# A decoder layer with 16384 gathered experts: block 0 ahead of block 1 in the first front, and a stream that is no longer parked in HBM

### Which function is being tuned?

```python
h = h + mixer_block(rmsnorm(h, g_mix), ...)          # latent attention (8 heads) and a short convolution, then w_o
h = h + memory_xattn(rmsnorm(h, g_x), ...)           # 4 heads over 256 memory tokens
q = (rmsnorm(h, g_ffn) @ w_pq)                       # 8 heads, two halves each
s = einsum('thcd,hcnd->thcn', q, sub_keys)           # 128 keys a half
# top 16 of each half, top 16 of their sums: 128 experts a token, gates = softmax
h = h + sum over the 128 experts of gelu(h_normed . u_expert) * gate * v_expert
out = rmsnorm(h, g_final)
```

### What was edited?

In the first front, block 0 is taken ahead of block 1 from the cross attention on. Its queries for heads 0 to 3 are made for one block at a time (`block_queries`, a new stage `pqb` in place of the first two `pq` jobs). DVE chooses head 0's experts ahead of block 1's cross output. Six units of row work go into the last two query jobs of this front, and the second front has six fewer (`oT` none, `ps` none). The eight cross chunks have a place of their own for this front (`folded`, over the row buffers) and are loaded ahead of w_o; so a gather into one of the first eight buffers waits for the last cross job that reads there. The stream stays in h: ACT copies a block to `acc_v` (`keep_h`), the first block of a group 8 pairs before its rows, the second at pair 16 of the first. x of the next group is loaded into `xs` ahead of the w_pq chunks, and once more into h in the next front, when both blocks have been copied. Only lines that differ stand here:

```diff
-FEWER = {"x": 3, "gc": 1, "hx": 1, "gb": 1, "wo": 1, "pT": 1, "nT": 2}
-ROOMS = [ROOM] + [dict((stage, n - (FEWER.get(stage, 0) if g == 1 else 0)) for stage, n in ROOM.items()) for g in range(1, NG)]
+FEWER = {"x": 3, "gc": 1, "hx": 1, "gb": 1, "wo": 1, "pT": 1, "nT": 2, "oT": 1, "ps": 1}
+FIRST_UNITS = 6
+ROOMS = [dict((stage, FIRST_UNITS // 2 if stage == "pq" else 0) for stage in ROOM)] + [dict((stage, n - (FEWER.get(stage, 0) if g == 1 else 0)) for stage, n in ROOM.items()) for g in range(1, NG)]
...
+        if g == 0:
+
+            for stage, at, who in (("hT", (0, 1, 2, 3), "A"), ("ca", (0, 2, 1), "A"), ("pT", (0, 1), "A"), ("cb", (0, 2), "D"),
+                                   ("ca", (3,), "A"), ("nT", (0, 1), "A"), ("pqb", (0,), "A"), ("ps", (0, 1), "A"),
+                                   ("pT", (2, 3), "A"), ("cb", (1, 3), "D"), ("nT", (2, 3), "A"), ("pqb", (1,), "A"),
+                                   ("ps", (4, 5), "A"), ("pq", (2, 3), "A"), ("ps", (2, 3, 6, 7), "A")):
+                some(stage, at, who)
+            continue
...
-            last += [JOB[g, stage, HB - 1]] * 2 + [JOB[g, stage, 2 * HB - 1]] * 2
-        last += [JOB[g, "pq", 1]] * 2 + [JOB[g, "ps", 4 * HB - 1]] + [JOB[g, "pq", 3]] * 2
+            if g == 0 and stage != "wo":
+                last += [JOB[g, "wo", 2 * HB - 1]] * 4
+            else:
+                last += [JOB[g, stage, HB - 1]] * 2 + [JOB[g, stage, 2 * HB - 1]] * 2
+        last += [JOB[g, "pq", 1] if g else JOB[g, "pqb", 1]] * 2 + [JOB[g, "ps", 4 * HB - 1]] + [JOB[g, "pq", 3]] * 2
...
+def early(g, c):
+
+    return g == 0 and C_A <= c < C_PQ
...
+        folded = at("folded", r0, [P, C_PQ - C_A, WCHUNK])
...
-                    if g == 0 and c == C_A:
-                        for s in range(2):
-                            sp.wait_ge(fold_stored[s], 16 * 2)
-                    if g == 0 and c == C_B:
-                        for s in range(2):
-                            sp.wait_ge(fold_stored[s], 16 * 4)
+                    if early(g, c):
+                        sp.dma_start(folded[:, c - C_A, 0:cols], src[k]).then_inc(folded_in[c - C_A], 16)
+                        continue
                     load_chunk(chunk_no(g, c), src[k], cols)
 
-            def load_x(g):
-                sp.dma_start(h[:], w["x"][g * GT:(g + 1) * GT, :].rearrange("(b p) d -> p b d", p=P)).then_inc(x_in, 16)
+            def load_x(g, dst, there):
+                sp.dma_start(dst[:], w["x"][g * GT:(g + 1) * GT, :].rearrange("(b p) d -> p b d", p=P)).then_inc(there, 16)
 
             def front(g):
                 loads(g, 0, C_HEAD)
                 if g:
+                    sp.wait_ge(h_set, g * HB)
+                    load_x(g, h, stream_in)
...
                         load_head(g, hd)
+                if g == 0:
+                    sp.wait_ge(sincos_set, 1)
+                    for s in range(2):
+                        sp.wait_ge(fold_stored[s], 16 * 4)
+                    loads(g, C_A, C_PQ)
                 loads(g, C_O, C_A)
                 filled(sp, g, "oT", HB - 1)
                 sp.dma_start(g_ffn[:], w["g_ffn"].to_broadcast([P, D])).then_inc(gffn_in, 16)
-                loads(g, C_A, CHUNKS)
-                sp.wait_ge(hn_set, (g + 1) * HB)
-                both = slice(g * HB, (g + 1) * HB)
-                sp.dma_start(h_park[both].rearrange("b p d -> p b d"), h[:]).then_inc(h_parked, 16)
+                if g:
+                    loads(g, C_A, C_PQ)
                 if g + 1 < NG:
-                    sp.wait_ge(h_parked, 16 * (g + 1))
-                    load_x(g + 1)
+                    load_x(g + 1, xs, x_in)
+                loads(g, C_PQ, CHUNKS)
...
-            for s in range(2):
-                pool.wait_ge(fold_stored[s], 16 * 4)
             for n in range(BLOCKS * EXPERTS):
                 b, k = n // EXPERTS, n % EXPERTS
                 if n % 2 == 0 and n // 2 in PART_AT:
                     pool.wait_ge(idx_set, PART_AT[n // 2] + 1)
                 m = n - RR
-                if m >= 0 and OWNED[m]:
+                if m < 0:
+                    filled(pool, 0, "ca" if n < C_B - C_A else "cb", 2 * HB - 1)
+                elif OWNED[m]:
                     pool.wait_ge(mm_set, OWN_BEFORE[m + 1])
-                elif m >= 0:
+                else:
                     pool.wait_ge(ax_set, ADDED_BEFORE[m + 1])
...
-            def load_h(b):
-
-                act.wait_ge(h_parked, 16 * (b // HB + 1))
+            def keep_h(b):
+
+                act.wait_ge(hn_set, b + 1)
                 if b >= 2:
                     act.wait_ge(out_stored[b % 2], 16 * (b // 2))
-                act.dma_start(acc_v[:, b % 2, :], h_park[b]).then_inc(h_in[b % 2], 16)
+                act.copy(acc_v[:, b % 2, :], h[:, b % HB, :]).then_inc(h_set, 1)
...
-                    if at_pair == BLOCK_PAIRS - 8 and b + 1 < BLOCKS:
-                        load_h(b + 1)
+                    if at_pair == (16 if (b + 1) % HB else BLOCK_PAIRS - 8) and b + 1 < BLOCKS:
+                        keep_h(b + 1)
...
-                    act.activation(junk[:], h[:, b, :], ACT.Square, accum_out=ss[:, b:b + 1])
+                    act.activation(junk[:], (xs if g else h)[:, b, :], ACT.Square, accum_out=ss[:, b:b + 1])
...
+
+                def block_queries_out(b):
+                    filled(act, g, "pqb", b)
+                    act.copy(T2[:, 0:4, tokens(b)], bank(g, "pqb", b).rearrange("p (m t) -> p m t", m=4)).then_inc(act_out, 1)
+
+                if g == 0:
+                    block_squares("wo", 0, 4, 12, XDIM, 2)
+                    for i in range(2):
+                        turned_out("hT", i, T)
+                    block_squares("wo", 1, 4, 12, XDIM, 2)
+                    for i in range(2, 4):
+                        turned_out("hT", i, T)
+                    for n, i in enumerate((0, 2, 1)):
+                        cross_exps(i, n)
+                    for i in range(2):
+                        turned_out("pT", i, T2)
+                    block_squares("cb", 0, 8, 16, 1.0, 0)
+                    cross_exps(3, 3)
+                    for i in range(2):
+                        turned_out("nT", i, T)
+                    block_queries_out(0)
+                    scores_out(0, 0)
+                    for i in range(2, 4):
+                        turned_out("pT", i, T2)
+                    block_squares("cb", 1, 8, 16, 1.0, 0)
+                    for i in range(2, 4):
+                        turned_out("nT", i, T)
+                    block_queries_out(1)
+                    scores_out(1, 0)
+                    for i in range(2, 4):
+                        take(work, ROOMS[g]["pq"])
+                        queries_out(i)
+                    for b in range(HB):
+                        scores_out(b, 1)
+                    return
...
-                    chunk_in(pe, chunk_no(g, c + q))
+                    weights_in(pe, g, c + q)
                     for k in range(4):
                         mm = pe.matmul(dst, src[:, 4 * q + k, tokens(b)],
-                                       chunk(chunk_no(g, c + q))[:, k * HALFC:(k + 1) * HALFC],
+                                       weights(g, c + q)[:, k * HALFC:(k + 1) * HALFC],
...
+                def block_queries(b):
+
+                    emptied(pe, g, "nT", 2 * b + 1)
+                    dst = open_bank(g, "pqb", b)
+                    for m in range(4):
+                        for q in range(2):
+                            chunk_in(pe, chunk_no(g, C_PQ + q))
+                            for k in range(4):
+                                mm = pe.matmul(dst[:, m * P:(m + 1) * P],
+                                               chunk(chunk_no(g, C_PQ + q))[:, k * HALFC + m * P:k * HALFC + (m + 1) * P],
+                                               T[:, 4 * q + k, tokens(b)], start=(q == 0 and k == 0), stop=(q == 1 and k == 3))
+                    mm.then_inc(bank_set, 1)
...
+                    chunk_in(pe, chunk_no(g, C_KEYS))
...
+                    banks = [open_bank(g, "ps", i + c) for c in range(2)]
+                    if g == 0 and j == 0:
+                        emptied(pe, g, "pqb", b)
+                    else:
+                        emptied(pe, g, "pq", 2 * j + 1)
...
+                if g == 0:
+                    for i in range(4):
+                        turn_stream(i)
+                    for i in (0, 2, 1):
+                        cross_scores(i)
+                    for i in range(2):
+                        turn_cross(i)
+                    for i in (0, 2):
+                        cross_out(i)
+                    cross_scores(3)
+                    for i in range(2):
+                        turn_normed(i)
+                    block_queries(0)
+                    scores(0, 0)
+                    for i in range(2, 4):
+                        turn_cross(i)
+                    for i in (1, 3):
+                        cross_out(i)
```

(44 more changed lines are left out.)

196 lines of the change are left out of this document (114 added, 82 removed).

### Where does the old version spend its time?

One profiled execution on the slowest core, in us unless ns is written; L12 is line 12 of the kernel. 1 busy time (PEld: TensorE's weight loads), 2 busy tenths in 40 slices (PEclk: granted clock), 3 DMA queues, 4 the chain that ended last, 5 costly groups with the idle time before them and its releaser, 6 DMA issues.

```text
span 3341.4 us, 29096 instructions
## 1 busy us (share of the span) xinstructions
PE 2690.4 (81%) x8088; PEld 1449.8 (43%) x8088; DVE 2216.9 (66%) x4746; ACT 1367.4 (41%) x3681; POOL 1217.3 (36%) x1051
## 2 busy tenths in 40 slices
PE   8988889878988798788888798698889766666666
PEld 7665456443435364453344454463335222222222
DVE  2021277796775868886774868886775877777765
ACT  1122133585433343673543343683533343333333
POOL 0000033443433334344444334343343444444543
PEclk9987999979999899899999899899999898899988
DMA  6422399999999999999999999999999999999998
GB/s 249 155 80 98 129 396 368 404 383 415 427 420 402 405 427 425 372 413 412 422 424 419 387 403 406 347 371 408 419 410 393 427 427 427 427 426 414 425 427 346
DMA packets 187459, 1247.42 MB, mean 373 GB/s; under 512 B 22049, under 2 KB 31265, under 8 KB 41377
## 3 DMA queue, kind: packets, MB, share of 16 engines
q0 software_dynamic: 147456, 1073.81, 78.0%
q1 hardware_dynamic: 36384, 154.98, 11.9%
q10 hardware_dynamic: 3456, 16.78, 1.2%
HBM read 1224.77 MB, written 20.71 MB: 373 GB/s over the span
## 4 chain that ended last, share of the span: by engine, by line
PE 38%; DMA 36%; DVE 11%; ACT 6%; issue 4%; POOL 3%; DVEq 2%; ACTq 1%; SPq 0%; POOLq 0%
DMA rows<-in_experts,idx 30%; PE ps L942 14%; PE ps L975 8%; PE ps L961 7%; DVE rows L1340 3%; POOL rows L642 3%; DVE acc_v L1351 2%; DMA wbuf<-in_w_conv 2%; PE ps L1000 2%; ACT L802 1%; DMA wbuf<-in_w_o 1%; PE ps L928 1%; DMA wbuf<-in_w_ckvr 1%; PE ps L1013 1%; PE ps L1018 1%
## 5 line engine op out<-in xcount | busy, mean ns | idle before, releaser
L642 POOL DMA_INDIRECT rows<-in_experts,idx x1024 | 1213.6, 1185 | 2099.8 <-PE ps L942 1104.7
L942 PE MATMUL ps<-rows,diag 128*128 128x512 f32 x2952 | 1516.6, 652 | 366.2 <-ACT diag L695 338.2
L1340 DVE CUSTOM_DVE_ANT_0 rows<-rows,hn 128x1024 f32<-128x1024 f32 x1024 | 1236.9, 1224 | 648.0 <-DMA rows<-in_experts,idx 631.7
L942 PEld LDWEIGHTS ps<-rows,diag 128*128 128x128 f32 x2952 | 585.6, 208 | 1138.1 <-ACT diag L695 549.2
L684 ACT ACTIVATE gelu<-dots 128x1 f32<-128x1 f32 x1024 | 206.7, 202 | 1397.3 <-DVE dots L1340 1381.9
L975 PE MATMUL ps<-T,wbuf 128*128 128x256 f32 x1600 | 390.3, 395 | 67.3 <-DMA wbuf<-in_w_conv 33.4
L975 PEld LDWEIGHTS ps<-T,wbuf 128*128 128x128 f32 x1600 | 313.0, 198 | 170.4 <-issue 51.0
L961 PE MATMUL ps<-wbuf,T 128*128 128x512 f32 x768 | 361.6, 610 | 19.3 <-ACT T L850 8.7
L1351 DVE SCALAR_TENSOR_TENSOR acc_v<-rows,weight,acc_v 128x1024 f32<-128x1024 f32 x286 | 366.7, 1282 | 0.6 <-ACT weight L688 0.6
L688 ACT ACTIVATE weight<-gelu,gate 128x1 f32<-128x1 f32 x1024 | 301.8, 295 | 75.2 <-DVE gate L1319 3.6
L695 ACT ACTIVATE diag<-ident,weight 128x128 f32<-128x128 f32 x738 | 296.4, 402 | 65.8 <-PE ps L942 4.2
(11 more groups left out here) (201 smaller groups left out, 1835.2 us busy)
## 6 DMA issues: line engine op xcount, KB each, us to landing
wbuf<-in_w_conv SPq DMA_DIRECT2D x24, 1024.0 KB, 9.2
wbuf<-in_w_o SPq DMA_DIRECT2D x16, 1024.0 KB, 9.2
wbuf<-cross_a SPq DMA_DIRECT2D x16, 1024.0 KB, 9.3
wbuf<-cross_b SPq DMA_DIRECT2D x16, 1024.0 KB, 9.2
wbuf<-in_w_pq SPq DMA_DIRECT2D x16, 1024.0 KB, 9.3
rows<-in_experts,idx POOLq DMA_INDIRECT x1024, 12.5
wbuf<-in_w_cq SPq DMA_DIRECT2D x8, 768.0 KB, 9.3
wbuf<-in_w_ckvr SPq DMA_DIRECT2D x8, 576.0 KB, 8.7
```

The source lines that it names most:

```text
L642: pool.indirect_dma_start(out=rows[n % RR][:], out_offset=None, in_=w["experts"][:, :], in_offset=bass.IndirectOffsetOnAxis(ap=idx[:, b % ...
L942: mm = pe.matmul(ps[:, 6 + half, :], diag[:, m % DIAGS, :], rows[n % RR][:, D + half * HALFC:D + (half + 1) * HALFC], start=(k == 0), stop ...
L1340: dve.tensor_tensor_reduce(out=rows[n % RR][:, 0:D], in0=rows[n % RR][:, 0:D], in1=hn[:, b % 3, :], scale=1.0, scalar=0.0, op0=ALU.mult, o ...
```

### How long did it take before?

| | |
|---|---|
| median of 3 runs | 3350.63 us (3347.19 to 3352.07) |
| the profiled execution | 3343.47 us, span 3341.4 us |
| PE busy | 2690.4 us (81%) |
| DVE busy | 2216.9 us (66%) |
| ACT busy | 1367.4 us (41%) |
| DMA | 1247.42 MB, 373 GB/s over the span |
| share of the gathers' queue | 78.0% of 16 DMA engines' span |

### What happened to the run time?

The edit hardly moved the run time (-0.43%).

Over five alternating runs each, the changed kernel took 3335.97 us in the median (3329.79 to 3341.59) and the kernel before 3350.63 (3342.17 to 3352.52): a ratio of 0.9957, 95% interval 0.9936 to 0.9978. That is 14.7 us faster, between 7 and 21. The forecast was 23.3 us (3327), with 3302 to 3350 as its range; "nothing moves" (3349) lies outside both intervals. The profiled execution after took 3334.8 us for a span of 3333.0.

A forecast was written before the change was run, and what follows sets the result against it. The kernel was taken as 420 us without rows, then a byte-bound stream. A remaining lead of 13.5 us plus 9.8 us of saved bytes made 23.3 us off, 3327 us against the median, range 3302 to 3350.

The forecast's parts named there:

- nothing moves: Whole kernel: early lead lost and the 4.2 MB hidden, PE the bound under the fronts; 3349 us, chance 0.11.
- What bounds the kernel: Whole kernel: 420 us without rows, then a stream of bytes at best 427 GB/s, 2.46 us a gather.
- Part 1: First front's new order: gather 1 at 386.4 in place of 420.2, 34 us earlier; gather 9 at 419.
- The last rival: First front: first product waits for the gates' exponentials on ACT, rows start at 412; no chance of its own.
- Part 2: Handover to the second front: PE begins 14 us later, stage c 12 us later; six units done leave 17.5 us lead.
- The slower rival: First front's last two w_pq chunks land late beside gathers, second front pays nothing back; 3364 us, chance 0.08.
- The table load: Square root table load on ACT: 1.28 us counted; with the skill page's drain, handover 1.4 us later, forecast 3328.4.
- Part 3: Second front, six units fewer at oT and ps: 25.5 of 29.5 us return, leaving a 13.5 us lead.
- Part 4: Stream kept on chip from 440 us on: 4.2 MB less traffic, 9.8 us at 427 GB/s if bytes bind.
- The likeliest case: Whole kernel: the forecast itself, 23.3 us faster, 3327 us, chance 0.52.
- the whole 34 us stay: Whole kernel: gather 1's full lead survives because the stream is bound by bytes; 3307 us, chance 0.14.
- The lead is lost in the second front: Second front: six units return only PE's time, which pays the 12 us; bytes remain; 3341 us, chance 0.15.

The follow-up runs named there:

- the stream alone: Kernel before, with h kept on chip and x loaded into xs in place of parking in HBM; order and units as before: 0.9981, then 0.9970.
- the order: Changed kernel with h stored to HBM and reloaded as before, new first-front order and moved units kept, against the kernel before: 0.9981, then 0.9980.
- the halved chunks: Changed kernel with the eight cross chunks of fronts two to four loaded at half width, against the kernel before: 0.9866, 3302.36 us.
- the eight copies: Changed kernel plus eight 1.05 MB copies of x to a spare tensor in the third front, against the kernel before: 1.0031, 3358.9 us.

### Why was the prediction right or wrong?

- **What bounds the kernel**: right. Added and removed bytes both move the end by their DMA time or a little more, under the fronts as well as in the tail.
- **Part 1**: right on gather 1 (386.4 us as forecast) and on the cost of 128 columns (the first block query took 7.4 us; forecast 7.0, upper bound 14.1). The second took 8.9. The last rival did not occur as it was told: the first product ran at 406.6 us and waited for no exponential. The gates' sum waited for the exponential until 413.1, and the second product stood behind it, but PE took its first row only at 421.1, without a wait, behind the w_pq chunk and 20 query matmuls. So the chunk and PE's order set gather 9, which came at 423.3 (forecast 419): 2.1 us because the two loads were issued at 407.6 in place of 405.5 (the second query), 2.2 because the landing took 7.1 us in place of 4.9, a figure read from a place where no gather ran. In two more executions of this code it took 6.7 and 5.8.
- **Part 2**: the lead at stage c was 17.5 us in the forecast and 13.2 in the trace (29.5 less 16.3). The later query jobs are not where it went, since PE reached the handover at 452.9 as forecast (452): 6 us had been allowed from the last query job to ACT's entry, and 3.3 were used. The term that was mis-sized is the 18 us from there to stage c. I had taken them from 20.4 by calling some of it startup of the first rows; it took 21.9, in all three executions of this code. PE has six rows in that stretch (24 matmuls on rows) and had five before. For the landing, the windows of the changed kernel show what the chunks met:

```profile
386.00:398.00 12.00, 6.79 (x20) 3.42 (x18) 4.22 (x16) 3.31 (x5) 8.30 (x8) 0.87 0.81 309
398.00:408.00 10.00, 8.89 (x65) 8.69 (x64) 8.39 (x40) 0.98 (x2) 0.00 (x0) 0.81 1.01 426
```

  12 us at 309 GB/s and 10 at 426 are 8.0 MB of the 8.4 of gathers 1 to 8, so the last of them was still moving when the chunks were issued; that is 1 of the 2.2 us. The slower rival had this mechanism, with 4 us, about twice its size, and it was wrong that nothing else would come back. The Trainium skill's page "DMA: Bandwidth & Descriptors", section "Queues, rings and completion order", has each DMA engine take turns between the queues that have work. The delay does not speak against this; no run here tells turns from a plain order of arrival.
- **The table load**: the trace decides against the drain. ACT's loads for the two roots of the new order:

```profile
392.85 1.28 ACT L685 ACT_TABLE_LOAD   x1
394.14 0.29 ACT L685 ACTIVATE std<-ss,eps 128x1 f32<-128x1 f32 x1
...
450.21 1.28 ACT L685 ACT_TABLE_LOAD   x1
451.50 0.30 ACT L685 ACTIVATE std<-ss,eps 128x2 f32<-128x2 f32 x1
```

  The square that each of them follows ends directly ahead, and the root starts 1.29 us after the load. The 1283 ns of the Trainium skill's page "ScalarE: Activation LUTs", section "What ACT_TABLE_LOAD costs", are there; its drain of 1380 ns is not, neither before nor behind the load.
- **Part 3**: right that most of the 29.5 us come back, and too large. From the start of stage c to the third front are 658.9 us before, 659.9 and 657.0 with the stream alone, and 636.0, 637.6 and 637.2 in three executions of the changed code: about 22 us back, 22.8 in the pair of profiled executions, where I took 25.5 (bounds 11 to 29.5). The two units at oT gave their 9.8 us in full: the stretch ahead of oT is about 10 us shorter. The four at ps gave 12 (oT to the third front: 324.4 us before, 311.8 to 312.1 after), and there the sentence at fault stands: "without four it needs 19.6 us less of DMA". It needs that much less, but PE could no longer make the DMAs' time pay; their share fell to 0.89. The same four units taken out at ca gave 18 to 20. I had also written that eight buffers cover a short stop of PE. They did (1.01 while PE waited for w_pq), but not the 30 us behind it, in which PE has too few rows to give back. One sign that I had named for being wrong came true here: GB/s lower at oT and ps, 380 in place of 414 and 360 in place of 407.
- **Part 4**: borne out. Forecast 9.8 us; timed alone, 10.0 and 6.4, with 9.8 inside both intervals. In single traces it can hardly be seen (the third front was 737.5 us long before and 737.1 after), since 2.5 us a front is below the scatter between executions, and only the tail shows its part: from gather 761 to the last, 658.5 us before and 656.2 after, 2.3 us for two loads of 0.52 MB. This part is sure: the tail took 658.1 to 659.3 us in the three executions with parking and 655.2 to 656.8 in the eleven without.
- **The sum**: the order gave 6.4 and 6.7 us by itself where the forecast had 13.5. The marks give the same: part 2 is 4.3 us short, part 3 in the same pair of executions 2.7, which leaves 6.5 of 13.5, and the third front does begin 6.5 us earlier (1117.37 and 1110.84). With the stream's 6 to 10 that is 13 to 17, and measured were 14.7 and 11.4. The likeliest case held in its mechanism; its size was too large by 9 to 12 us, and the lead is where most of that lies. That the whole 34 us stay and that it gets slower are excluded. "The lead is lost in the second front" (9.7 us) was nearer in size to both series than my own 23.3, yet its ground (of the units only PE's time comes back, 12 us after the open waits) is not what was seen: about 22 us came back.

**Open.** Why the halved chunks gained 12.5 us in the third front for 9.8 us of bytes, and the eight copies cost 24.6 for 19.7, was not tried; both may be scatter of 3 us or holes that such transfers leave. The copies also stood in SP's queue ahead of the chunks, and go from memory to memory. Nor was the gate's path (exponentials ahead of block 1's scores on ACT) tried.

### What carries over to other kernels?

Where DMA and the engine that frees its buffers are nearly level, a unit of work moved earlier pays only as much as the stretch that it left can still feed the DMAs. Read the DMA share there, and take units out where the DMAs stay nearly full without them (a share of 0.96 here at ca), not where they cover a weight chunk's landing (at ps). The share tells the direction and not the price. When gains and losses of several stretches are added, let each stretch begin at the mark where the one before it ended. A chunk's landing time is to be read from a place with the same traffic around it. Small savings of bytes that no single trace shows can still be real, and want a timed experiment of their own.

### What did the hardware show that was not expected?

The two block queries are the same 64 matmuls: 7.41 us the first time and 8.88 the second (8.84 to 10.35 in ten other executions with this order). The granted clock was 1.00 from 352 to 374 us, and 0.81 in the window from 398 to 408 above; the second stands behind a wait of 5.2 us for the norm. So it ran for part of its time at the lower of the two levels, 1.2 GHz, and the lost 1.5 us come with the idle PE ahead of it. Halving the columns halved the time of a pass (0.116 us at 128 columns, 0.22 at 256) as long as the clock was full.
